# Routing with fewer steps, and a third granule of the known experts loaded ahead

## The chip, the cores and the metric

The program runs on one core of a Trainium2 chip. The metric is the device time of one execution in microseconds, the median of three runs.

## The reference

A first block (a Mamba-like mixer with a Fourier part, then a SwiGLU) is followed by a second block of two layers. Each layer of the second block has a mixer (latent attention in layer 0, pooling in layer 1), a norm, a mixture of experts and a norm. The change is about the mixture of experts (1024 tokens of 1024 numbers, 64 experts in 8 groups, hidden width 256, all fp32). Cut to it:

```python
g_sel = argmax(hf @ w_grp + b_grp)                        # one of 8 groups for each token
e_logits = (hf @ w_exp + b_exp) of the group chosen       # 8 experts
top_p, top_i = lax.top_k(softmax(e_logits), 2)
gate = softmax(g_logits)[g_sel] * top_p / sum(top_p)
expert = g_sel * 8 + top_i                                # 2048 pairs of token and expert
...
hb = jax.nn.silu(xb @ w1[e]) * (xb @ w3[e])               # the rows of each expert
y = hb @ w2[e]
out = zeros.at[tok].add(y * gate)
```

## The kernel before

**Experts, windows and turns.** `routing` counts the tokens of each expert and ranks the experts by their counts. The ranks come out in `K.ORD` on one partition. Ranks 4w to 4w+3 are window w. The constant `C_TIE` puts experts 0 to 3 ahead of all others, so window 0 is always experts 0 to 3, the known group. `WINDOW_PASSES` gives each window one to four passes. A pass takes 32 rows of each of its four experts at once: TensorE multiplies four strips of 32 columns, one for each expert. `TURNS` is the order in which the windows are worked on: windows 10 and 11 with one pass each (turns 0 and 1), then the known window 0 with four passes (turn 2), and so on, 16 turns.

**Granules, pieces and places.** The weights of an expert are three granules: two halves of w1 and w3, and w2. Granule n = 3 * turn + g consists of four pieces, one for each expert of the window, 1 MB each. Layer 0 and layer 1 load 192 pieces each. There are 18 places of 1 MB: 13 in `moe_ring`, four in `x`, one at the top (`moe_top`). The planner `piece_places` gives every piece a place and says which granule held that place before (`FOLLOWS`). It deals first to the granules in `KNOWN`, in the order of `SEATS`, then to all others in their order of use, each time to the place that has been held longest:

```python
for n in KNOWN + tuple(n for n in range(LAST + 1) if n not in KNOWN):
    for j in range(GROUPS):
        s = min(range(len(SEATS)), key=lambda s: (held[s], s if n < FIRST_KNOWN + GRANULES else -s))
        home[n, j], follows[n, j] = SEATS[s], held[s]
```

`KNOWN` is granules 6 and 7, the first two of turn 2. Their eight pieces need no rank and are loaded before and in the routing block (`load_known`). The other ten places go to granules 0, 1 and two pieces of granule 2. The other two pieces of granule 2 follow granule 0, those of granule 3 follow granules 0 and 1, those of granule 4 follow 1 and 2, those of granule 5 follow 2 and 3, those of granule 8 follow 3 and 4. From granule 9 on, a granule's pieces follow those of four and five granules before it.

**Order of work in a layer.** One queue of SyncE (SP) issues all pieces, in their order, in L2692. Ahead of a piece it waits until TensorE is done with the granule that the piece follows: the semaphore `gd` after the first product's first half, `hm` after its second half, `ym` after the second product. Before the first piece of each turn that isn't known SP reads four ranks from `K.ORD` (L2708). A piece that waits holds up everything behind it. `AT_ONCE` are the ranked pieces that follow nothing. SP issues those in the routing block as soon as the ranks are there (`order_ok`), except the one in the top place, which it issues behind the block.

The routing block goes on, mostly on VectorE: the rank of each token within its expert, its row and pass, 16 pairs of one-hot tiles (`RO`, `BO`), which TensorE multiplies one by one (L2869), and from the product the row numbers `K.SIDX` and `K.GIDX` (L3011). ScalarE makes seven of the `BO` tiles. Then the block ends for all engines. Each reads the overflow count (L3511), and branches over the code for overflow (L3525), which does not run with these inputs.

In `ranked_experts` GpSimd then issues four gathers of rows by `GIDX` (L3080). TensorE does six matmuls of `keep_busy` (L147, three calls of a 512 column fp32 matmul in two parts), then transposes the gathered rows (L3110). After this the turns run: first product (L3131), next turn's transposes, transposes of h (L3146), second product (L3183). Each product waits until all four pieces of its granule have landed.

Of the kernel before, what the change touches and what calls it, by code (L numbers as in the profile page):

```python
# [68 lines left out]
SEATS = (0, 1, 2, 3, 9, 10, 11, 8, 4, 5, 12, 14, 6, 7, 15, 16, 13, 17)  # L69
# [7 lines left out]
C_TAB = C_TIE + 64  # L77
C_CAP = C_TAB + 64
C_COL = C_CAP + 64
C_W = C_COL + 2  # L80

# [5 lines left out]
def constant_table():  # L87
# [26 lines left out]
    t[:, C_TAB:C_TAB + NE] = np.array(FIRST_PASS)[e // GROUPS] * P + 32 * (e % GROUPS) + 8192 * (passes - 1)  # L114
    t[:, C_CAP:C_CAP + NE] = 32 * passes
    t[:NE, C_COL] = tie
    t[:NE, C_COL + 1] = e
    return t
# [2538 lines left out]
KNOWN = (FIRST_KNOWN, FIRST_KNOWN + 1)  # L2657
# [132 lines left out]

def routing(nc, K, A, layer, tag, R):


    ps, cst = K.ps, K.cst
    br, xe, r_, Ak, AS = R.br, R.xe, R.r_, R.Ak, R.AS
    with ExitStack() as ctx:
        def sb(n, s, d=F32):
# [3 lines left out]
        rk, ok_, sl, ge, d_ = (sb(n, [P, 2, NT]) for n in ("rk", "ok", "sl", "ge", "d"))  # L2801
        one_f = sb("one_f", [NE, P])
        vrow, G2, R1, TV, TC, DVM, OC = (sb(n, [NE, NE]) for n in ("vrow", "G2", "R1", "TV", "TC", "DVM", "OC"))
        cc, vcol, rankc, vc, capc, dc, ovc, ovs, oec = (sb(n, [NE, 1]) for n in ("cc", "vcol", "rankc", "vc", "capc", "dc", "ovc", "ovs", "oec"))
        om = sb("om", [NE, 8])
        Vrow = sb("Vrow", [P, NE])
        vi, ri, sbi, cpi, osi, hii = (sb(n, [P, 2, NT], I32) for n in ("vi", "ri", "sbi", "cpi", "osi", "hii"))
        sbf, cpf, osf, hif = (sb(n, [P, 2, NT]) for n in ("sbf", "cpf", "osf", "hif"))
        one, before = sb("one", [P, P], BF16), sb("before", [P, P], BF16)
        sli, rwi, bli = (sb(n, [P, 2, NT], I32) for n in ("sli", "rwi", "bli"))  # L2810
        rwf, blf, nbl = sb("rwf", [P, 2, NT]), sb("blf", [P, 2, NT]), sb("nbl", [P, 2, NT])
        ntk = sb("ntk", [P, 2 * NT])
        RO = [sb(f"RO{i}", [P, P]) for i in range(4)]
        BO = [sb(f"BO{i}", [P, NB]) for i in range(4)]
        vt, v0 = sb("vt", [P, NB]), sb("v0", [P, NB])
        BA = [sb(f"BA{n}", [P, NB]) for n in range(7)]
        exd, rmm, oh_ok, tmm, ones_ok = (K.sem(tag + n) for n in ("exd", "rmm", "oh_ok", "tmm", "ones"))
        before_ok, cmm, block_ok, act_ok = (K.sem(tag + n) for n in ("before_ok", "cmm", "block_ok", "act_ok"))
        by_act = range(3, 2 * NT, 2)
        rank_ok, order_mm, order_ok, v_ok, v_mm, oe_ok, eo_mm = (K.sem(tag + n) for n in (  # L2820
            "rank_ok", "order_mm", "order_ok", "v_ok", "v_mm", "oe_ok", "eo_mm"))

        with nc.Block() as block:
            @block.sync
            def _(sp):
                load_known(sp, K, A, layer, 7, 8)
                sp.wait_ge(order_ok, 1)
                first = ranked(sp, K, TURNS[0])
                for n, j in AT_ONCE:
                    if n < GRANULES:  # L2830
                        load_piece(sp, K, A, layer, n, j, first[j], K.g_in[n % AHEAD])

            @block.gpsimd
            def _(pool):
                pool.memset(one[:, :], 1.0).then_inc(ones_ok, 1)
                pool.memset(one_f[:, :], 1.0)
                pool.tensor_copy(before[:, :], cst[:, C_SUP:C_SUP + P]).then_inc(before_ok, 1)

            @block.tensor
            def _(pe):  # L2840
# [11 lines left out]
                for t in range(NT - 1):  # L2852
                    last = pe.matmul(ps[2][:, (t + 1) * NE:NT * NE].rearrange("p (t e) -> p t e", e=NE), one[:, :],
                                     AS[:, t:t + 1, :].to_broadcast([P, NT - 1 - t, NE]), start=False, stop=t == NT - 2)
                last.then_inc(cmm, 1)
# [3 lines left out]
                pe.wait_ge(v_ok, 1)  # L2859
                pe.matmul(ps[1][:, 0:NE], one_f[:, :], DVM[:, :], start=True, stop=True)  # L2860
                pe.matmul(ps[0][0:NE, NE:NE + 1], cst[0:NE, C_UP:C_UP + NE], ovc[:, :], start=True, stop=True)
                pe.matmul(ps[0][0:1, 2 * NE:2 * NE + 1], ovc[:, :], one_f[:, 0:1], start=True, stop=True).then_inc(v_mm, 1)
                pe.wait_ge(oe_ok, 1)
                pe.matmul(ps[5][0:1, 0:NE], one_f[:, 0:1], OC[:, :], start=True, stop=True).then_inc(eo_mm, 1)
                for n in range(2 * NT):
                    pe.wait_ge(oh_ok, n + 1)
                    if n in by_act:
                        pe.wait_ge(act_ok, by_act.index(n) + 1)
                    pe.matmul(ps[6][:, 0:NB], RO[n % 4][:, :], BO[n % 4][:, :], start=n == 0, stop=n == 2 * NT - 1).then_inc(tmm, 1)  # L2869

            @block.scalar
            def _(act):
# [3 lines left out]
                for xg in gather_buffers(K):  # L2876
                    act.activation(xg.rearrange("p (k n) -> p k n", n=P), cst[:, C_ID:C_ID + P].unsqueeze(1).to_broadcast([P, KD, P]), ACT.Copy, scale=0.0)
                act.wait_ge(block_ok, 1)
                for i, n in enumerate(by_act):
                    act.activation(BA[i][:, :], cst[:, C_IOTA:C_IOTA + NB], ACT.Abs, bias=nbl[:, n // NT, n % NT:n % NT + 1])  # L2880
                act.drain()
                for i, n in enumerate(by_act):
                    if n >= 4:
                        act.wait_ge(tmm, n - 3)
                    act.activation(BO[n % 4][:, :], BA[i][:, :], ACT.Relu, scale=ntk[:, n:n + 1], bias=cst[:, C_TOK + n:C_TOK + n + 1]).then_inc(act_ok, 1)

            @block.vector
            def _(dve):
# [3 lines left out]
                dve.tensor_single_scalar(ntk[:, :], cst[:, C_TOK:C_TOK + 2 * NT], -1.0, ALU.mult)  # L2892
# [5 lines left out]
                dve.drain()  # L2898
                dve.tensor_scalar(G2[:, :], vrow[:, :], vcol[:, 0:1], None, ALU.is_gt)
                dve.drain()  # L2900
                dve.tensor_reduce(rankc[:, :], G2[:, :], AX.X, ALU.add)
                dve.drain()
                dve.tensor_scalar(R1[:, :], iota(NE)[0:NE], rankc[:, 0:1], None, ALU.is_equal).then_inc(rank_ok, 1)
                dve.drain()
                dve.tensor_tensor(TV[:, :], R1[:, :], cst[0:NE, C_TAB:C_TAB + NE], ALU.mult)
                dve.tensor_tensor(TC[:, :], R1[:, :], cst[0:NE, C_CAP:C_CAP + NE], ALU.mult)
                dve.drain()
                dve.tensor_reduce(vc[:, :], TV[:, :], AX.X, ALU.add)
                dve.tensor_reduce(capc[:, :], TC[:, :], AX.X, ALU.add)
                dve.drain()  # L2910
                dve.tensor_tensor(dc[:, :], cc[:, :], capc[:, :], ALU.subtract)
                dve.tensor_scalar(DVM[:, :], cst[0:NE, C_ID:C_ID + NE], vc[:, 0:1], None, ALU.mult)
                dve.drain()
                dve.tensor_scalar(om[:, :], cst[0:NE, C_THR:C_THR + 8], dc[:, 0:1], None, ALU.is_lt)
                dve.drain()
                dve.tensor_reduce(ovc[:, :], om[:, :], AX.X, ALU.add)
                dve.drain()
                dve.tensor_single_scalar(ovs[:, :], ovc[:, :], 32768.0, ALU.mult)
                dve.drain()
                dve.scalar_tensor_tensor(out=DVM[:, :], in0=cst[0:NE, C_SUP:C_SUP + NE], scalar=ovs[:, 0:1], in1=DVM[:, :], op0=ALU.mult, op1=ALU.add).then_inc(v_ok, 1)  # L2920
                dve.wait_ge(order_mm, 1)
                dve.tensor_copy(K.ORD[:, :], ps[4][0:1, 0:NE]).then_inc(order_ok, 1)
# [3 lines left out]
                for k in range(2):  # L2926
                    dve.tensor_tensor(b3[k], Ak[k][:, :, :], ps[2][:, :].rearrange("p (t e) -> p t e", e=NE), ALU.mult)
                dve.drain()
                for k in range(2):
                    dve.tensor_reduce(rk[:, k, :], b3[k], AX.X, ALU.add)  # L2930
                dve.wait_ge(v_mm, 1)
                dve.tensor_copy(Vrow[:, :], ps[1][:, 0:NE])
                dve.tensor_copy(oec[:, :], ps[0][0:NE, NE:NE + 1])
                dve.tensor_copy(K.EO[:, OVER:OVER + 1], ps[0][0:1, 2 * NE:2 * NE + 1])
                dve.drain()
                for k in range(2):
                    dve.tensor_tensor(b3[k], Ak[k][:, :, :], Vrow[:, :].unsqueeze(1).to_broadcast([P, NT, NE]), ALU.mult)
                dve.tensor_scalar(OC[:, :], iota(OVER)[0:NE], oec[:, 0:1], None, ALU.is_ge).then_inc(oe_ok, 1)
                dve.drain()
                for k in range(2):  # L2940
                    dve.tensor_reduce(ok_[:, k, :], b3[k], AX.X, ALU.add)
                dve.drain()
                dve.tensor_copy(vi[:, :, :], ok_[:, :, :])
                dve.tensor_copy(ri[:, :, :], rk[:, :, :])
                dve.drain()
                dve.tensor_single_scalar(sbi[:, :, :], vi[:, :, :], 8191, ALU.bitwise_and)
# [68 lines left out]
def ranked_experts(nc, K, A, layer, tag, ctx, E):  # L3015
# [58 lines left out]
    def gpsimd(pool):  # L3074
        def gather(q):
            if q >= MAIN:
                return
# [1022 lines left out]
```

## Time and profile before

| what | us |
|---|---|
| median of three runs | 3280.99 (3271.0 to 3282.21) |
| the profiled execution | 3282.73 |
| its span, first to last instruction | 3280.9 |
| TensorE busy | 2813.0 (86%) |
| VectorE busy | 1559.1 (48%) |
| ScalarE busy | 940.7 (29%) |
| GpSimd busy | 322.1 (10%) |

Times in the profile count from the span's start. The expert stage of layer 0 lies from about 2050 to 2560 us, that of layer 1 from about 2710 to 3220 us; their routing is ahead of them. "SPq" rows are issues of transfers, not the transfers. The DMA share of a window is the mean busy share of the core's 16 DMA engines. "[1.81 <-DMA ...]" at the end of a row is idle time of the engine ahead of it and what ended it.

### The profile page before, as it was taken

How to read it: one execution, taken by the hardware profiler on the slowest of the kernel's cores; microseconds unless marked ns; L12 is line 12 of the kernel's file. 1: busy time of each engine (PE TensorE's matmuls, PEld its weight loads, DVE VectorE, ACT ScalarE, POOL GpSimd, SP SyncE). 2: the span in 40 equal slices, each digit the busy share in tenths (PEclk: the TensorE clock that was granted, in tenths of full speed). 3: DMA queues.
4: the chain of work that ended last, by engine and by line, in shares of the span. 5: the costliest groups of instructions: out<-in, count | busy, mean ns of one | idle time of the engine just before them, and what ended most of it. 6: DMA issues, size and time to landing. Idle time of an engine off the chain costs nothing. (4 is left out here: it accounts for less than half of the span.)

```text
span 3280.9 us, 43057 instructions
## 1 busy us (share of the span) xinstructions
PE 2813.0 (86%) x16709; PEld 1832.8 (56%) x16709; DVE 1559.1 (48%) x2502; ACT 940.7 (29%) x1565; POOL 322.1 (10%) x388
## 2 busy tenths in 40 slices
PE   5999879897999999999999997698878766988785
PEld 3678778575888878865555576233222552333231
DVE  3148868558777766764555556011111571111114
ACT  6112322244322324444333432011001451111014
POOL 0000045300000000120101000111100001111100
PEclk8999989898999999999999997899999978999897
DMA  7511100212322338550000125899999759999996
GB/s 290 204 56 38 65 14 1 116 52 77 109 97 96 109 107 276 189 178 7 7 7 4 52 94 209 366 399 424 424 423 416 268 200 378 399 424 424 423 415 254
DMA packets 196700, 663.63 MB, mean 202 GB/s; under 512 B 42039, under 2 KB 83070, under 8 KB 142734
## 3 DMA queue, kind: packets, MB, share of 16 engines
q1 hardware_dynamic: 178062, 627.26, 49.0%
q0 software_dynamic: 18432, 33.60, 2.7%
q8 instruction: 133, 2.18, 0.3%
q14 instruction: 73, 0.60, 0.1%
HBM read 614.36 MB, written 79.95 MB: 212 GB/s over the span
## 5 line engine op out<-in xcount | busy, mean ns | idle before, releaser
L3131 PE MATMUL psum<-moe_ring,hreg 128*32 128x512 f32 x2976 | 482.8, 633 | 90.1 <-DMA moe_ring<-in_moe_w 48.2
L3131 PEld LDWEIGHTS psum<-moe_ring,hreg 128*32 128x32 f32 x2976 | 146.6, 116 | 386.4 <-issue 319.7
L3131 PE MATMUL psum<-x,hreg 128*32 128x512 f32 x896 | 319.8, 650 | 13.4 <-DMA moe_ring<-in_moe_w 13.4
L3237 DVE TENSOR_TENSOR ex_hb<-ex_sil,psum 128x256 f32<-128x256 f32 x64 | 27.0, 422 | 577.9 <-ACT ex_sil L3210 577.9
L3183 PE MATMUL psum<-moe_ring,hreg 128*32 128x512 f32 x1344 | 221.9, 599 | 16.6 <-issue 14.6
L1351 PE MATMUL psum<-gu_hi,x1r 128*128 128x512 f32 x712 | 226.6, 394 | 7.9 <-DVE x1r L1478 3.8
L1704 PE MATMUL psum<-dn_op 128*128 128x512 f32 x924 | 212.7, 393 | 4.3 <-DVE dn_op L1799 4.3
L1704 PEld LDWEIGHTS psum<-dn_op 128*128 128x128 f32 x924 | 175.3, 190 | 41.7 <-DVE dn_op L1799 5.1
L3210 ACT ACTIVATE ex_sil<-psum 128x256 f32<-128x256 f32 x64 | 24.6, 385 | 566.8 <-PE psum L3131 566.8
L1351 PE MATMUL psum<-gu_hi,gu_er 128*128 128x512 f32 x504 | 158.5, 389 | 0.0
L1351 PEld LDWEIGHTS psum<-gu_hi,x1r 128*128 128x128 f32 x712 | 135.4, 190 | 37.8 <-DVE gu_lo L1474 7.4
L3250 DVE COPY ex_y<-psum 128x512 f32<-128x512 f32 x64 | 44.3, 692 | 219.7 <-PE psum L3183 192.7
L3183 PE MATMUL psum<-x,hreg 128*32 128x512 f32 x528 | 137.4, 600 | 5.6 <-DMA moe_ring<-in_moe_w 3.7
L1351 PE MATMUL psum<-gu_lo,x1r 128*128 128x512 f32 x356 | 140.0, 393 | 0.0
L3183 PEld LDWEIGHTS psum<-moe_ring,hreg 128*32 128x32 f32 x1344 | 68.4, 111 | 118.8 <-issue 117.7
L2400 DVE TENSOR_REDUCE at_nmx<-psum 128x1 f32<-128x896 f32 (+7 forms) x128 | 96.6, 755 | 56.9 <-PE psum L2292 56.9
L3217 ACT ACTIVATE ex_y<-psum 128x512 f32<-128x512 f32 x64 | 38.3, 598 | 286.7 <-PE psum L3183 256.3
L3080 POOL DMA_INDIRECT hreg<-xrow,GIDX x64 | 64.9, 1015 | 558.4 <-PE psum L3110 487.5
L683 DVE SCALAR_TENSOR_TENSOR pj_acc<-pj_pad,pj_cw,pj_acc 128x1024 f32<-128x1024 f32 x84 | 107.9, 1285 | 12.1 <-issue 10.3
L2408 DVE COPY x<-psum 128x512 f32<-128x512 f32 (+3 forms) x128 | 74.9, 585 | 76.1 <-PE psum L2304 76.1
L1351 PEld LDWEIGHTS psum<-gu_hi,gu_er 128*128 128x128 f32 x504 | 94.6, 188 | 19.6
L3131 PE MATMUL psum<-moe_top,hreg 128*32 128x512 f32 x224 | 104.6, 622 | 0.0
(643 smaller groups left out, 5893.3 us busy)
## 6 DMA issues: line engine op xcount, KB each, us to landing
moe_ring<-in_moe_w SPq DMA_DIRECT2D x256, 1024.0 KB, 19.2
x<-in_moe_w SPq DMA_DIRECT2D x96, 1024.0 KB, 21.6
moe_top<-in_moe_w SPq DMA_DIRECT2D x24, 1024.0 KB, 21.0
x<-in_w_down SPq DMA_DIRECT2D x77, 256.0 KB, 3.0
x<-midrow SPq DMA_DIRECT2D x77, 256.0 KB, 3.5
XF<-in_w_ada SPq DMA_DIRECT2D x16, 1024.0 KB, 6.2
moe_ring<-yrow SPq DMA_DIRECT2D x16, 1024.0 KB, 10.2
xrow<-x SPq DMA_DIRECT2D x24, 512.0 KB, 3.5
```

The source lines that it names most:

```text
L683: last = dve.scalar_tensor_tensor(out=acc[s][:, :, :], in0=pad[s][:, :, tap:tap + ROW], scalar=w, in1=acc[s][:, :, :], op0=ALU.mult, op1=A ...
L1351: last = pe.matmul(ps[4 * (u % 2) + BANK[i]][:, :], weight(u, i, w)[:, k, :], x[i][:, k, :], start=k == 0 and n == 0, stop=k == 3 and n == 2)
L1704: last = pe.matmul(product(x, j), op[:, m, j * P:(j + 1) * P], op[:, w, :], start=p == 0 and z == 0, stop=p == NPAIR - 1 and z == 2)
L2400: dve.tensor_reduce(nmx[:, p % 2, i:i + 1], bank(n)[:, 0:(t + 1) * P], AX.X, ALU.max, negate=True).then_inc(mx, 1)
L2408: dve.tensor_copy(PT[w][:, 0:k, (t % 4) * P:(t % 4 + 1) * P], ps[4][:, 0:k * P].rearrange("p (k q) -> p k q", q=P)).then_inc(tv, 1)
L3080: pool.indirect_dma_start(xg[q % NG], None, K.xrow, bass.IndirectOffsetOnAxis(ap=K.GIDX[:, q:q + 1], axis=0), bounds_check=L - 1, oob_is_e ...
L3131: last = pe.matmul(ps[i][r, :], xT[i][:, k, r], place[HOME[n, j]][:, kk * 512:(kk + 1) * 512], start=k == 0, stop=k == KD - 1)
L3183: last = pe.matmul(ps[bank_pair(q)[h]][r, :], hT[i][:, kk, r], place[HOME[n, j]][:, kk * D + h * 512:kk * D + (h + 1) * 512], start=kk == ...
L3210: act.activation(sil[q % 2][:, :], ps[q - start[x]][:, 0:DE], ACT.Silu).then_inc(sild, 1)
L3217: act.activation(ysb[q % NY][:, 0:512], ps[bank_pair(q)[0]][:, :], ACT.Copy).then_inc(ya, 1)
L3237: dve.tensor_tensor(hb[i][:, :], sil[q % 2][:, :], ps[i][:, DE:2 * DE], ALU.mult).then_inc(hbd, 1)
L3250: dve.tensor_copy(ysb[q % NY][:, 512:1024], ps[bank_pair(q)[1]][:, :]).then_inc(yv, 1)
```

## The change

Five things change. (1) `KNOWN` has a third granule, granule 8, and `SEATS` is dealt anew. Twelve known pieces are loaded ahead, four more in the routing block. Six places are left for ranked pieces: granule 0 and two pieces of granule 1. The planner's rule is the same, and it now says that the last two pieces of granule 1 and the first two of granule 2 follow granule 0, the last two of granule 2 and the first two of granule 3 follow granule 1, and so on up to granule 5, whose pieces follow granules 3 and 4. From granule 9 on nothing changes. (2) Routing finds place, cap and rank of a token with one coded product instead of two, builds all `BO` tiles in three wide operations, and multiplies in bf16; the parts for overflow move to a function of their own that runs only with overflow. (3) The first four gathers stand in the routing block. (4) `keep_busy(pe, K, 0, 3)` ahead of turn 0 is gone. (5) Memory of the router's results is given back after the branch.

```diff
-SEATS = (0, 1, 2, 3, 9, 10, 11, 8, 4, 5, 12, 14, 6, 7, 15, 16, 13, 17)
+SEATS = (0, 1, 2, 3, 9, 10, 11, 8, 4, 5, 6, 7, 12, 14, 15, 16, 13, 17)
...
-KNOWN = (FIRST_KNOWN, FIRST_KNOWN + 1)
+KNOWN = (FIRST_KNOWN, FIRST_KNOWN + 1, FIRST_KNOWN + 2)
...
+def gather(pool, K, q, place, sem):
+    pool.indirect_dma_start(place, None, K.xrow, bass.IndirectOffsetOnAxis(ap=K.GIDX[:, q:q + 1], axis=0),
+                            bounds_check=L - 1, oob_is_err=False).then_inc(sem, 16)
...
-                load_known(sp, K, A, layer, 7, 8)
+                load_known(sp, K, A, layer, 7, 12)
...
-                pool.memset(one_f[:, :], 1.0)
                 pool.tensor_copy(before[:, :], cst[:, C_SUP:C_SUP + P]).then_inc(before_ok, 1)
+                pool.tensor_copy(numbers[:, :], cst[:, C_IOTA:C_IOTA + P]).then_inc(numbers_ok, 1)
+                pool.wait_ge(zeroed, 4)
+                pool.wait_ge(gidx_ok, 1)
+                for q, xg in enumerate(gather_buffers(K)):
+                    gather(pool, K, q, xg, K.ga[q])
...
+                pe.matmul(ps[2][:, :].rearrange("p (t e) -> p t e", e=NE), code[:, :],
+                          ranked_at[:, :].unsqueeze(1).to_broadcast([P, NT, NE]), start=False, stop=True).then_inc(cmm, 1)
...
-                    if n in by_act:
-                        pe.wait_ge(act_ok, by_act.index(n) + 1)
-                    pe.matmul(ps[6][:, 0:NB], RO[n % 4][:, :], BO[n % 4][:, :], start=n == 0, stop=n == 2 * NT - 1).then_inc(tmm, 1)
+                    last = pe.matmul(ps[6][:, 0:2 * MAIN], RO[:, n, :], BV[:, n, :, :].rearrange("p v b -> p (v b)"),
+                                     start=n == 0, stop=n == 2 * NT - 1)
+                last.then_inc(tmm, 1)
...
+                dve.tensor_tensor(BO[:, :, :], iota(MAIN).unsqueeze(1).to_broadcast([P, 2 * NT, MAIN]),
+                                  blf[:, :].unsqueeze(2).to_broadcast([P, 2 * NT, MAIN]), ALU.is_equal)
...
+                for v in range(2):
+                    last = dve.tensor_tensor(BV[:, :, v, :], BO[:, :, :],
...
+                for n in range(2 * NT):
+                    dve.tensor_scalar(RO[:, n, :], numbers[:, :], rwf[:, n:n + 1], None, ALU.is_equal).then_inc(oh_ok, 1)
...
-        for q in range(NG + passes[0]):
-            gather(q)
+        for q in range(NG, NG + passes[0]):
+            rows(q)
...
-        keep_busy(pe, K, 0, 3)
         turn_x(0)
...
         with nc.If(overflow > 0):
+            overflow_routing(nc, K, f"or{layer}_", R)
             experts(nc, K, A, layer, f"ov{layer}_", MAIN, OVER, [K.sem(f"ov{layer}_w{s}") for s in range(4)], 0)
```

## Rows read from the trace of the kernel before

**Rows 1.** The page's slices of the span, 40 equal ones, DMA's busy tenths

```profile
DMA  7511100212322338550000125899999759999996
```

**Rows 2.** Windows: busy us of PE, PEld, DVE, ACT, POOL; PEclk, DMA share, GB/s

```profile
2065.00:2073.00 8.00, 7.17 (x56) 3.12 (x58) 0.69 (x1) 1.88 (x2) 0.99 (x1) 0.95 0.05 12
2076.00:2108.00 32.00, 18.45 (x110) 5.11 (x109) 2.23 (x4) 1.74 (x4) 2.00 (x2) 0.79 1.01 421
2160.00:2166.00 6.00, 6.00 (x64) 2.20 (x60) 1.13 (x2) 0.94 (x2) 1.89 (x2) 1.00 0.58 197
2180.00:2520.00 340.00, 284.02 (x2412) 104.28 (x2408) 46.67 (x78) 34.16 (x65) 40.24 (x40) 0.94 1.01 423
```

**Rows 3.** Timeline of SP's queue: start, us, line, issue, count; both layers

```profile
2072.50 3.60 SPq L2692 DMA_DIRECT2D moe_ring<-in_moe_w  x3
...
2085.17 0.85 SPq L2692 DMA_DIRECT2D moe_ring<-in_moe_w  x2
...
2095.25 0.33 SPq L2692 DMA_DIRECT2D moe_ring<-in_moe_w  x1
...
2107.60 0.81 SPq L2692 DMA_DIRECT2D moe_ring<-in_moe_w  x2
...
2163.32 2.05 SPq L2692 DMA_DIRECT2D moe_ring<-in_moe_w  x4
...
2728.73 3.60 SPq L2692 DMA_DIRECT2D moe_ring<-in_moe_w  x3
...
2739.98 0.85 SPq L2692 DMA_DIRECT2D moe_ring<-in_moe_w  x2
...
2763.44 0.81 SPq L2692 DMA_DIRECT2D moe_ring<-in_moe_w  x2
```

**Rows 4.** Timeline of TensorE: the first matmul of a granule; idle before, what ended it

```profile
2068.65 0.63 PE L3131 MATMUL psum<-moe_ring,hreg 128*32 128x512 f32 x3 [0.83 <-ACT hreg L3203]
...
2079.84 1.06 PE L3183 MATMUL psum<-x,hreg 128*32 128x512 f32 x1 [1.81 <-DMA moe_ring<-in_moe_w]
...
2089.79 1.03 PE L3131 MATMUL psum<-moe_ring,hreg 128*32 128x512 f32 x1 [4.83 <-DMA moe_ring<-in_moe_w]
...
2101.09 1.07 PE L3131 MATMUL psum<-x,hreg 128*32 128x512 f32 x2 [6.04 <-DMA moe_ring<-in_moe_w]
...
2736.14 0.62 PE L3183 MATMUL psum<-x,hreg 128*32 128x512 f32 x1 [1.88 <-DMA moe_ring<-in_moe_w]
...
2757.42 1.07 PE L3131 MATMUL psum<-x,hreg 128*32 128x512 f32 x2 [4.59 <-DMA moe_ring<-in_moe_w]
```

**Rows 5.** Timeline of VectorE in routing: where its parts begin, and its last operation

```profile
2033.23 0.21 DVE L2932 COPY ro_Vrow<-psum 128x64 f32<-128x64 f32 x1
...
2036.53 0.17 DVE L2943 CAST ro_vi<-ro_ok 128x16 int32<-128x16 f32 x1
...
2040.72 0.28 DVE L2987 TENSOR_SCALAR ro_RO<-cst,ro_rwf 128x128 f32<-128x128 f32 x1
2040.92 0.32 DVE L2989 TENSOR_SCALAR ro_BO<-cst,ro_blf 128x96 f32<-128x96 f32 x1
...
2050.10 0.21 DVE L3011 TENSOR_SCALAR GIDX<-SIDX 128x96 int32<-128x96 int32 x1
...
2709.54 0.21 DVE L3011 TENSOR_SCALAR GIDX<-SIDX 128x96 int32<-128x96 int32 x1
```

**Rows 6.** Timeline of GpSimd: the first and the last of layer 0's four gathers

```profile
2052.39 1.22 POOL L3080 DMA_INDIRECT hreg<-xrow,GIDX  x1 [26.27 <-issue]
...
2056.52 0.99 POOL L3080 DMA_INDIRECT hreg<-xrow,GIDX  x1 [0.30 <-issue]
```

**Rows 7.** Line 3525, the branch over the overflow code: ns min/median/max, TensorE's queue

```profile
L3525 PEldq COMPARE_BRANCH  x2: 5787/6384/6980, 2051.2 to 2710.5; - x2
```

**Rows 8.** Timeline of TensorE: keep_busy behind the branch, both layers

```profile
2062.66 4.29 PE L147 MATMUL psum<-cst 128*128 128x512 f32 x6 [13.55 <-issue]
...
2717.51 4.64 PE L147 MATMUL psum<-cst 128*128 128x512 f32 x6 [9.16 <-issue]
```

## What the change does to the time, predicted

> **What bounds the kernel now.** I read the page first. Its slices of the span show two long stretches with the transfer engines at 9 tenths, slices 27 to 31 and 34 to 39 [rows 1]: the two expert stages, which I call layer 0 and layer 1. The windows then say what ends last in them: from 2180 to 2520 us the DMA share is 1.01 at 423 GB/s, while TensorE is busy 284 of 340 us [rows 2]. A stage is 192 pieces of 1 MB, so a piece costs 2.48 us of a full queue. There the queue sets the end, and a queue that starts late ends late.
>
> The reader should next look for the places where the queue is empty. Two windows show them: 2065 to 2073 us has share 0.05, and 2160 to 2166 us has 0.58 [rows 2]. In the first, all 18 places are full and TensorE has not yet given one back. In the second, they are full again: TensorE works through turn 2, the known group with its four passes, and only the end of that turn's granule 8 frees the four places whose refills go out at 2163.32 [rows 3]. From granule 4's end (SP's issue at 2107.60) to that point TensorE alone decides: transposes for four passes, then granules 5 to 8, which have all landed. So the whole stream behind 2163 us hangs on the moment granule 4 is done, and that moment hangs on how fast turns 0 and 1 go round. This is the place to price the change, not the share of the whole stage.
>
> How turns 0 and 1 go now: SP's rows [rows 3] and TensorE's rows with what ended their idle time [rows 4]. Granule 0 starts at 2068.65 and its release lets SP issue at 2072.50, 3.85 us later. Granule 2 waits for the two pieces issued at that moment and starts at 2079.84, so two pieces into an empty queue cost 7.34 us from issue to use; layer 1 has the same pair at 2728.73 and 2736.14, 7.41 us. From TensorE's start to SP's next issue one step took 5.33 us (2079.84 to 2085.17), 5.46 (2089.79 to 2095.25) and 6.51 (2101.09 to 2107.60), in layer 1 3.84 (2736.14 to 2739.98) and 6.02 (2757.42 to 2763.44). From the release of granule 0 to that of granule 4: 35.1 us in layer 0 and 34.7 in layer 1, with the queue full throughout (2076 to 2108 us, share 1.01) [rows 2 to 4].
>
> **Known granule loaded ahead.** It adds no place and no byte. Before, 8 known and 10 ranked pieces fill the 18 places, after, 12 and 6. The queue is done with all 18 before TensorE frees one, in both: four more known pieces take 4 x 2.48 = 9.9 us and four ranked ones fewer wait for the ranks. Nothing is gained there, since turn 2 never waits for granule 8 now.
>
> What it takes away is depth. The ten ranked places hold granules 0, 1 and half of 2. The six hold granule 0 and half of 1. By the planner's rule every later piece then follows one of the granule just before it or the one before that: granule 1's last two pieces follow granule 0, granule 2's last two follow granule 1, 3's follow 2, and 4's follow 3. Each granule n+1 can start only when two pieces issued at the release of n have landed. That is four round trips in a row, each 7.4 us of landing and one step of TensorE. Other work inside the trip (transposes of the next rows, the gate, the transposes of h) lies under the 7.4.
>
> A step's length depends on the wait ahead of it. After waits of 1.8 and 1.9 us it took 5.33 us in one layer and 3.84, all at the high clock, in the other; after waits of 4.6 us and more it took 5.46, 6.51 and 6.02 [rows 3, 4]. The window 2076 to 2108 shows a granted clock of 0.79, a mix of the two levels, 1.2 and 2.4 GHz [rows 2]. The new waits are about 7 us, but granule 2's, behind the work on h, is some 3. I take 5.33 for granule 2 and 6.0 for granules 1, 3 and 4: 4 x 7.4 + 5.33 + 18.0 = 52.9 us against 35.1 and 34.7. The loop costs 17.8 us in layer 0 and 18.2 in layer 1. The Trainium skill (TensorE: Matmul & The Clock Gate, "HAM oscillation") says that where the work on a tile is shorter than the wait for the next, each tile starts at the low clock. The three steps behind the longer waits agree, the 3.84 us step does not; by that rule all four would take 6.51, and the sum would be 5.4 us higher over both layers. I keep the mixed value.
>
> **Shorter routing.** The stretch from 2033.23 to 2036.53 (the second pair of products with ranks, 3.3 us) goes; the chain of small integer operations from 2036.53 to 2040.72 (4.2 us) shrinks from some eleven dependent levels to five, 2.3 us less; the one-hot loop and the tail, 2040.72 to 2050.10 (9.4 us), in which VectorE keeps step with TensorE's four buffers, become three operations on 128x512 (bounded by the 3.3 us that four such and their copies took: 2.5), 16 of 0.20 to 0.28 us, 3.2 to 4.5, and a tail of 1.3 [rows 5]. Saved: 3.3 + 2.3 + (9.4 - 2.5 - 3.2 - 1.3) = 8.0 us; bounds 6.5, with the one-hots at 0.28, and 9. The row numbers are ready at 2042.3 rather than 2050.3, in layer 1 at 2701.75 rather than 2709.75. The ranks come as now to within half a microsecond, and the queue is busy with known pieces then.
>
> **Gathers moved in front of the branch, keep_busy gone.** Four gathers take GpSimd from 2052.39 to 2057.5, 1.3 us each [rows 6]. They now stand inside the routing block, so its end waits 5.2 us for them: 2047.6. Behind it every engine reads the overflow count and branches. For TensorE that branch takes 5.8 to 7.0 us [rows 7]. From the row numbers to the first matmul after the branch it is now 12.35 us in layer 0 (2050.31 to 2062.66) and 7.76 in layer 1 (2709.75 to 2717.51) [rows 5, 8]; layer 0 has a second pause behind the branch. With 6.7 (the branch alone) to 12.35 behind 2047.6, TensorE's transposes start between 2054.3 and 2060.0; middle 2057.1. In layer 1: 2707.05 + 7.76 to 12.35, I take 2716.0. The rows have landed by then. The Trainium skill (Runtime: NRT & Kernel Launch, "Instruction fetch mechanics") says that a taken branch to code outside the window must fetch it before going on. The 5.8 and 7.0 us agree; it gives no other sum.
>
> keep_busy was 4.29 us [rows 8], all of it ahead of the first transposes in layer 0, partly under the gathers in layer 1. Its going is in the starts above, but granule 0 then meets the low clock: 6.0 us, not 3.85. With 1.7 to 2.2 us from the last keep_busy to granule 0 (2066.95 to 2068.65 now) [rows 4, 8]: layer 0's first release is at 2057.1 + 2.2 + 6.0 = 2065.3, 7.2 us earlier than 2072.50; layer 1's at 2716.0 + 2.2 + 6.0 = 2724.2, 4.5 earlier.
>
> The code for overflow is jumped over; its edits cost nothing.
>
> **The sum.** Layer 0: -7.2 + 17.8 = +10.6. Layer 1: -4.5 + 18.2 = +13.7. Together +24.3 on the profiled execution's 3282.7 us, so 3307.0. The median shown, 3281.0, lies 1.7 below that execution: 3305.3, I say 3305. All of it reaches the end, because the queue stood empty at granule 8 in both layers and is full ever after.
>
> Bounds: the earliest starts (2054.3, 2714.8), 1.7 us, all steps at the high clock (3.85, then four of 7.34 + 3.84): -12.7 + 9.6 and -8.4 + 10.0, that is -1.5. The latest starts (2060.0, 2719.4), 2.2, 6.51 throughout: -3.8 + 20.6 and -0.6 + 21.0, that is +37. So 3279 to 3318.
>
> **The rivals.** (1) The clock stays high or the head starts early: the trips are there but cheap. For: layer 1's step of 3.84. Against: the three slow ones. 3281 to 3295; 0.16. (2) Faster: the stage is bound by bytes through the queue, so the 9.9 us of known pieces moved ahead of the ranks come off each layer: 3281.0 - 19.8 = 3261. For it: share 1.01. It decides if the queue does not run dry at granule 8. Against: it does, 0.58 at 2160 to 2166. 0.06. (3) Slower still: the low clock on every step and the second pause behind the branch in both layers, 3318 and more; 0.08. The forecast, 3295 to 3318, has 0.70.
>
> Half a per cent, 16 us, is about what can be told from no change. Faster is rival 2 and a sliver of 1: 0.07. Within half a per cent (up to 3297): most of 1, 0.14. Slower: 0.79. The range 3286 to 3318 leaves out rival 2, the edge of 1 and rival 3. The forecast's own range is 3295 to 3318.
>
> **What would show it.** In the profile after: row numbers near 2042, granule 0's release near 2065; then in turns 0 and 1 SP's issues in fours, 12 to 14 us apart, TensorE's starts ended by the transfer each time, and a DMA share near 0.75 where it was 1.01; granule 4's release near 2118. Turn 2's end at granule 8 should again meet an empty queue, 44 to 45 us after granule 5. If the share stays at 1.0 through turns 0 and 1, the depth was enough and I am wrong; if the stream behind turn 2 ends no later although granule 4 is late, the queue had slack that I did not see.

## The result, and the profile after

The changed kernel takes 3325.62 us (median of four runs, 3323.09 to 3327.6); the kernel before took 3281.6 us (median of four, 3271.0 to 3285.44). The ratio is 1.0139, 95% interval 1.0127 to 1.0151: slower by 44 us, where 24 were forecast, and 8 us above the forecast's range of 3295 to 3318. The direction and the loop of four trips were right; the head of the stage was not. The profiled execution has a span of 3325.8 us, 44.9 more than before.

The page's slices, TensorE's clock and the DMA share, to be read against [rows 1]:

```profile
PEclk9999899898999999999999995899999867999998
DMA  7511200222333347530000307899999567899996
```

The two expert stages begin in slices 25 and 33. In layer 1 the DMA digits rise slowly, 5, 6, 7, 8, before the 9s of the full queue come in slice 36; before, a 9 stood in slice 34 already. The clock dips to 5 and to 6 in slices 25 and 33.

The rows below show times from the span's start. Where the text compares two kernels, it counts from the end of the operation that writes the ranks (`K.ORD`), at 2026.13 us here and at 2030.77 before. Of these 4.6 us, 4.4 come from ahead of the routing block, where the program is the same: over the ten profiled executions of this document the point lies anywhere between 2023.3 and 2030.8. VectorE's timeline in layer 0, the ranks and the last two operations of the routing:

```profile
2025.92 0.21 DVE L2921 CAST ORD<-psum 1x64 int32<-1x64 f32 x1
...
2036.51 0.18 DVE L2972 CAST SIDX<-ro_vt 128x32 int32<-128x32 f32 x1
2036.77 0.18 DVE L2974 TENSOR_SCALAR GIDX<-SIDX 128x32 int32<-128x32 int32 x1
```

The row numbers are ready 10.83 us behind the ranks, in both layers, where it was 19.54 and 19.60: the shorter routing saves 8.7 us each time (8.0 forecast). Then the gathers. First what the transfers' view says of them between 2030 and 2060 us (count, median us from issue to landing), then their line with the least, median and greatest time to landing. Behind them come the rows of the block's end, on the line of `nc.Block()` in layer 0 (ns, start). A DRAIN is the instruction with which an engine finishes its part of a block; the next code starts when all engines are through theirs.

```profile
hreg<-xrow,GIDX POOLq DMA_INDIRECT x4, 11.8
...
L2799 POOL DMA_INDIRECT hreg<-xrow,GIDX x4: 989/998/1214, 2037.9 to 2042.0; - x4
...
DMA to landing us min/median/max: 8.4/11.8/13.3
```

```profile
L2830 PEldq DRAIN  x1: 290/290/290, 2035.4 to 2035.4; - x1
L2830 DVEq DRAIN  x1: 190/190/190, 2036.8 to 2036.8; - x1
L2830 POOLq DRAIN  x1: 16274/16274/16274, 2039.2 to 2039.2; - x1
```

This is the row of the case. All other engines are at the block's end by 2037. GpSimd's own drain begins at 2039.24 and ends 16.27 us later, at 2055.51. The last gather was issued at 2042.04 and landed 13.3 us later, at 2055.3. GpSimd's own work on it was over by 2043.0, so 12.5 us of the drain hold nothing but flight. The block doesn't end when the gathers are issued, it ends when they have landed. The last of the weight pieces issued at the ranks lands at 2055.0, so the gathers fly beside them. In layer 1 the drain takes 13.59 us (2723.0 to 2736.6), and the last gather lands at 2736.4. Then the branch over the overflow code, on VectorE's queue and on TensorE's (ns least, median, greatest):

```profile
L3592 DVEq COMPARE_BRANCH  x2: 72/75/78, 2056.4 to 2737.2; - x2
L3592 PEldq COMPARE_BRANCH  x2: 3575/3944/4314, 2056.4 to 2737.3; - x2
```

SP's queue: the issues that follow a release, of granules 0 to 4 and 8 in layer 0 and of granules 0 and 4 in layer 1. They answer to [rows 3]:

```profile
2070.14 0.33 SPq L2699 DMA_DIRECT2D moe_ring<-in_moe_w  x1
...
2083.87 0.33 SPq L2699 DMA_DIRECT2D moe_ring<-in_moe_w  x1
...
2097.58 0.33 SPq L2699 DMA_DIRECT2D moe_ring<-in_moe_w  x1
...
2111.92 0.33 SPq L2699 DMA_DIRECT2D moe_ring<-in_moe_w  x1
...
2125.22 0.33 SPq L2699 DMA_DIRECT2D moe_ring<-in_moe_w  x1
...
2183.22 2.08 SPq L2699 DMA_DIRECT2D moe_ring<-in_moe_w  x4
...
2753.07 0.33 SPq L2699 DMA_DIRECT2D moe_ring<-in_moe_w  x1
...
2807.97 0.33 SPq L2699 DMA_DIRECT2D moe_ring<-in_moe_w  x1
```

TensorE's timeline in layer 0, the first transposes and the first matmul of granules 0 to 5, with the idle time ahead and what ended it, against [rows 4]:

```profile
2060.76 1.97 PE L3167 MATMUL psum<-cst,hreg 128*128 128x128 f32 x8 [25.08 <-issue]
...
2063.56 1.03 PE L3188 MATMUL psum<-moe_ring,hreg 128*32 128x512 f32 x1 [0.83 <-issue]
...
2077.36 1.06 PE L3188 MATMUL psum<-x,hreg 128*32 128x512 f32 x1 [7.44 <-DMA x<-in_moe_w]
...
2091.13 1.07 PE L3240 MATMUL psum<-x,hreg 128*32 128x512 f32 x2 [5.16 <-DMA x<-in_moe_w]
...
2106.17 1.03 PE L3188 MATMUL psum<-x,hreg 128*32 128x512 f32 x1 [8.81 <-DMA x<-in_moe_w]
...
2119.11 1.07 PE L3188 MATMUL psum<-x,hreg 128*32 128x512 f32 x2 [7.39 <-DMA x<-in_moe_w]
...
2132.93 0.62 PE L3240 MATMUL psum<-x,hreg 128*32 128x512 f32 x1 [1.29 <-DMA x<-in_moe_w]
```

And the windows of the loop, of the wait for granule 8's end, and of the full queue behind it, against [rows 2]:

```profile
2070.00:2125.00 55.00, 25.41 (x139) 6.59 (x140) 2.23 (x4) 1.58 (x3) 2.00 (x2) 0.69 0.77 312
2178.00:2184.00 6.00, 6.00 (x60) 2.21 (x56) 1.38 (x2) 1.20 (x2) 1.78 (x2) 1.00 0.30 114
2200.00:2540.00 340.00, 283.31 (x2404) 103.67 (x2400) 46.68 (x78) 34.16 (x65) 40.24 (x40) 0.94 1.01 423
```

The reader should see a ping-pong. SP issues, 7.2 to 8.6 us later TensorE starts, 5.8 to 6.5 us later SP issues again; the queue is in use 0.77 of the time, TensorE 0.46, neither is the bound, and the clock granted is 0.69. Each wait is ended by the transfer. The four trips take 55.1 us in layer 0 and 54.9 in layer 1, where 35.1 and 34.7 passed between the same releases. Behind granule 8 the stream is as it was, 1.01 and 423 GB/s, only later. So the time went where the empty places of [rows 2] had pointed: into the way to granule 8's end.

The balance, by SP's issues, in us behind the ranks:

| | granule 0 released | 0 to 4 | 4 to 8 | granule 8 released |
|---|---|---|---|---|
| layer 0 before / after | 41.7 / 44.0 | 35.1 / 55.1 | 55.7 / 58.0 | 132.5 / 157.1 |
| layer 1 before / after | 38.6 / 43.1 | 34.7 / 54.9 | 55.7 / 58.0 | 129.0 / 156.0 |

Layer 0 loses 24.6 us and layer 1 loses 27.0. From that come off the 4.6 us by which this execution wrote its ranks earlier, and 2.0 behind granule 8: 45.0, and the spans differ by 44.9.

### The profile page after: what moved, and what is told of

Read it like the earlier page. It is cut to its first block and busy times, and to the rows that moved or that the text cites. A ratio compares the mean times of both kernels' runs of the same rounds, so it can differ in the third digit from the quotient of the medians.

```text
span 3325.8 us, 42817 instructions
## 1 busy us (share of the span) xinstructions
PE 2799.6 (84%) x16655; PEld 1809.6 (54%) x16657; DVE 1544.6 (46%) x2438; ACT 930.4 (28%) x1537; POOL 322.3 (10%) x388
## 5 line engine op out<-in xcount | busy, mean ns | idle before, releaser
L3188 PE MATMUL psum<-moe_ring,hreg 128*32 128x512 f32 x2880 | 486.0, 624 | 83.8 <-DMA moe_ring<-in_moe_w 41.2
L3188 PE MATMUL psum<-x,hreg 128*32 128x512 f32 x960 | 328.0, 678 | 52.7 <-DMA x<-in_moe_w 47.2
L3240 PE MATMUL psum<-moe_ring,hreg 128*32 128x512 f32 x1328 | 229.0, 604 | 16.6 <-issue 15.2
L3266 ACT ACTIVATE ex_sil<-psum 128x256 f32<-128x256 f32 x64 | 24.6, 385 | 606.4 <-PE psum L3188 606.4
L3240 PE MATMUL psum<-x,hreg 128*32 128x512 f32 x560 | 144.5, 640 | 13.8 <-DMA x<-in_moe_w 13.0
L3188 PEld LDWEIGHTS psum<-x,hreg 128*32 128x32 f32 x960 | 79.2, 123 | 108.9 <-issue 69.4
L3188 PE MATMUL psum<-moe_top,hreg 128*32 128x512 f32 x256 | 125.4, 646 | 0.0
L3167 PE MATMUL psum<-cst,hreg 128*128 128x128 f32 x512 | 72.4, 285 | 56.9 <-issue 46.5
## 6 DMA issues: line engine op xcount, KB each, us to landing
moe_ring<-yrow SPq DMA_DIRECT2D x16, 1024.0 KB, 10.8
```

The source lines that it names most:

```text
L3167: last = pe.transpose(ps[4 + h][:, k * P:(k + 1) * P], xg[q % NG][:, (4 * h + k) * P:(4 * h + k + 1) * P], ident)
L3188: last = pe.matmul(ps[i][r, :], xT[i][:, k, r], place[HOME[n, j]][:, kk * 512:(kk + 1) * 512], start=k == 0, stop=k == KD - 1)
L3240: last = pe.matmul(ps[bank_pair(q)[h]][r, :], hT[i][:, kk, r], place[HOME[n, j]][:, kk * D + h * 512:kk * D + (h + 1) * 512], start=kk == ...
L3266: act.activation(sil[q % 2][:, :], ps[q - start[x]][:, 0:DE], ACT.Silu).then_inc(sild, 1)
```

## The experiments

Each kernel ran with the kernel before beside it on the same chip. The first four shared their runs of before (median 3282.39 us), the last four theirs (3281.05 us). The two questions were: what are depth, routing and the place of the gathers worth one by one, and is it the landing that the block's end waits for? Where a run moves gathers, the waits and gathers of the overflow code, which doesn't run, are changed to match; those lines are left out below.

**Depth alone.** The kernel before, with the third known granule.

```diff
-SEATS = (0, 1, 2, 3, 9, 10, 11, 8, 4, 5, 12, 14, 6, 7, 15, 16, 13, 17)
+SEATS = (0, 1, 2, 3, 9, 10, 11, 8, 4, 5, 6, 7, 12, 14, 15, 16, 13, 17)
-KNOWN = (FIRST_KNOWN, FIRST_KNOWN + 1)
+KNOWN = (FIRST_KNOWN, FIRST_KNOWN + 1, FIRST_KNOWN + 2)
-                load_known(sp, K, A, layer, 7, 8)
+                load_known(sp, K, A, layer, 7, 12)
```

> The kernel before with only the third known granule and the new SEATS: routing, gathers and keep_busy as before. Theory 1 (depth): with six ranked places each of four granules waits for two pieces issued at the release of the one before, so release 0 to release 4 takes 52 to 56 us instead of 35 in both layers, and granule 5 starts cold; 3318 to 3328 us. Theory 2 (head: the loss comes from the late start behind the gathers and from the missing keep_busy): 3281 to 3290 us. Theory 3 (transfer queue bound by bytes, the known pieces are a gain): 3261 to 3275 us.

Measured: 3319.09 us, ratio 1.0115 (1.0098 to 1.0132). The way from release 0 to release 4 is 54.1 and 54.0 us. Four more pieces known ahead cost 36.7 us; all that they may have gained is 0.2 and 1.8 us at granule 0's release. `SEATS` goes with the third granule in every run, so the order of the places was not tried apart; what ends each wait is the landing of a piece, as above.

**Depth undone.** The changed kernel with two known granules and the `SEATS` of before.

```diff
-KNOWN = (FIRST_KNOWN, FIRST_KNOWN + 1, FIRST_KNOWN + 2)
+KNOWN = (FIRST_KNOWN, FIRST_KNOWN + 1)
...
-                load_known(sp, K, A, layer, 7, 12)
+                load_known(sp, K, A, layer, 7, 8)
```

> The changed kernel with two known granules and the old SEATS; shorter routing, gathers in the routing block and no keep_busy stay. Theory 1 (depth): release 0 to release 4 is back at 35 to 37 us; only the head is later than before, by 2 to 5 us a layer, so 3281 to 3293 us. Theory 2 (head): nothing much comes back, 3315 to 3326 us.

Measured: 3289.78 us, ratio 1.0022 (1.0011 to 1.0032). The loop is back at 33.9 and 34.6 us, and still the kernel isn't faster than before, though its routing is 8.7 us shorter twice: granule 0 is released 44.5 and 48.5 us behind the ranks (41.7 and 38.6 before). In layer 1 the last gather is issued at 2699.6 and lands at 2714.7, 15 us later; nine ranked pieces were issued ahead of it, and six of them hadn't landed yet. The drains take 18.2 and 18.0 us, and the first transposes start no earlier than before (36.6 us behind the ranks where it was 36.0, in layer 1 35.5 where it was 32.8): the saving is lost whole by then. The rest of the loss lies in granule 0, which starts at the low clock, and in layer 1 has a pause of 1.6 us besides.

**Gathers behind the branch.** The changed kernel, its gathers where they stood before.

```diff
-                pool.wait_ge(zeroed, 4)
-                pool.wait_ge(gidx_ok, 1)
-                for q, xg in enumerate(gather_buffers(K)):
-                    gather(pool, K, q, xg, K.ga[q])
...
-        for q in range(NG, NG + passes[0]):
+        for q in range(NG + passes[0]):
             rows(q)
```

> The changed kernel with the first four gathers issued behind the branch again. The routing block no longer ends with GpSimd's drain (16.3 and 13.6 us in the changed kernel). If the drain was on the path: the branch starts some 18 us earlier, the first product as soon as the rows have landed, about 10 us earlier in each layer, 3303 to 3309 us in all. If the start is set by something else (places full, code behind the branch): 3320 to 3326 us.

Measured: 3308.72 us, ratio 1.0083 (1.0066 to 1.01). The block's end on GpSimd, the same line as above, both layers:

```profile
L2830 POOLq DRAIN  x2: 712/714/717, 2018.5 to 2691.5; - x2
```

0.7 us where it was 16.3 and 13.6. Granule 0 is released 33.0 and 35.6 us behind the ranks, 11.0 and 7.5 earlier; the loop stays at 55.1 and 55.2. The gathers land no sooner, the first at 2047.1, 10.7 us from its issue. But the branch now runs under their flight instead of behind it, and the start waits for the first of the four alone.

**One gather inside.** What remained open was whether the drain waits for landing, or is long for another reason of GpSimd's, for instance the issuing itself. The changed kernel with the first gather in the block and three behind the branch:

```diff
-                for q, xg in enumerate(gather_buffers(K)):
+                for q, xg in list(enumerate(gather_buffers(K)))[0:1]:
                     gather(pool, K, q, xg, K.ga[q])
...
-        for q in range(NG, NG + passes[0]):
+        for q in range(1, NG + passes[0]):
             rows(q)
```

> The changed kernel with only the first of the four gathers inside the routing block; the other three are issued behind the branch. Theory (the block ends when its gathers have landed, not when they have been issued): the first gather still lands some 8 us behind its issue, so GpSimd's drain at the block's end still takes 7 to 10 us where it took 16.3 and 13.6, granule 0 is released 6 to 9 us earlier in each layer, 3308 to 3316 us. Rival (the block's end waits only for the issuing, 1.3 us a gather): the drain takes 1 to 2 us, the release comes 14 us earlier in layer 0 and 12 in layer 1, some 3300.

Measured: 3311.93 us, ratio 1.0091 (1.0074 to 1.0107). Its drain:

```profile
L2830 POOLq DRAIN  x2: 8817/9012/9207, 2038.9 to 2715.5; - x2
```

8.8 and 9.2 us for a single gather of which GpSimd's own part is 1.2 and 1.1 us. It ends at 2047.7 in layer 0, and the gather lands at 2047.6; in layer 1 at 2724.7 and 2724.6. Granule 0 is released 36.7 and 34.3 us behind the ranks. The end of the block follows the landing of the last gather inside it, with one as with four. The rival, a drain as long as the issuing, would have been 1 to 2 us.

**Two known granules, short routing, gathers behind the branch, keep_busy kept.** Both costly parts undone:

```diff
+        keep_busy(pe, K, 0, 3)
         turn_x(0)
```

beside the edits of "Depth undone" and "Gathers behind the branch".

> The shorter routing alone: two known granules, gathers behind the branch, keep_busy ahead of turn 0 kept. Theory 1 (depth): turns 0 and 1 take 35 us from release to release as before, and the 8.7 us that routing saves start TensorE earlier; the empty stretch of the queue ahead of the first release is 10 us, so up to 8 us a layer come back: 3262 to 3272 us. If the earlier start meets pieces that have not landed: 3275 to 3282 us.

Measured: 3266.11 us, ratio 0.996 (0.9946 to 0.9974). This version beats both kernels, by 16 us the one before. SP's first release and the loop's window show how:

```profile
2056.74 3.61 SPq L2699 DMA_DIRECT2D moe_ring<-in_moe_w  x3
```

```profile
2070.00:2108.00 38.00, 25.80 (x186) 9.56 (x182) 5.00 (x8) 3.97 (x7) 5.94 (x6) 0.83 1.01 425
```

Release 0 is 29.7 us behind the ranks (41.7 before) in layer 0 and 36.2 (38.6) in layer 1, and the queue is full in the loop. (The window begins in the loop and ends behind it, release 4 is at 2094.7; from 2057 to 2095 us the share is 1.01 as well.) Of layer 0's 12.0 us, 2.9 are lost again by granule 4, since the loop starts while the ranked pieces are still arriving; granule 8 is released 9.2 and 2.9 us earlier. That makes 12 of the 16 us; most of the rest is ahead of layer 0's ranks, which this execution reached 3.7 us before the one of the kernel before.

**The same without keep_busy.**

```diff
-        keep_busy(pe, K, 0, 3)
         turn_x(0)
```

> Two known granules, the shorter routing, the four gathers behind the branch, and no keep_busy ahead of the first transposes (the run e4_two_known_behind_busy, 3266.1 us, without its keep_busy). Theory: keep_busy costs its 4.3 us where the rows have landed already and gives 2.5 us back in granule 0; the two nearly cancel, 3262 to 3270. Rival: the low clock lasts beyond granule 0 and each of the next three steps is 1 to 2 us longer, in a loop in which only one wait of 7.3 us is left: 3272 to 3282.

Measured: 3266.94 us, ratio 0.9959 (0.9944 to 0.9973). No difference: release 0 comes at 32.8 us instead of 29.7 in layer 0, but granule 8's at 123.4 in both. Here keep_busy lies under the gathers' flight (first transposes 23.9 us behind the ranks with it, 23.7 without), and what it gives back in granule 0 the queue takes again, which is full in the loop.

**The same with keep_busy and a third known granule.** `SEATS` of the changed kernel as well.

```diff
-KNOWN = (FIRST_KNOWN, FIRST_KNOWN + 1)
+KNOWN = (FIRST_KNOWN, FIRST_KNOWN + 1, FIRST_KNOWN + 2)
...
-                load_known(sp, K, A, layer, 7, 8)
+                load_known(sp, K, A, layer, 7, 12)
```

> Three known granules, the shorter routing, the gathers behind the branch, keep_busy kept: the run e4_two_known_behind_busy with the third known granule alone added. Theory: the four trips in a row cost what they cost with the old routing (3319.1 against 3282.4, 36.7 us): 3266.1 + 36.7 = 3303, range 3298 to 3310. Rival: the earlier start of the loop hides part of the trips, since the queue is still loading pieces then: below 3295.

Measured: 3305.23 us, ratio 1.0073 (1.0056 to 1.009). The loop takes 54.4 and 54.3 us. The early start hides next to nothing of the trips. So the price of depth was measured three times with different routing and gathers, as differences of ratios: 1.15% (to the kernel before), 1.17% (the changed kernel against the one with depth undone) and 1.13% (here), 37 to 38 us each.

**Matmuls in the waits.** Is it the low clock that makes a step of the loop 6.5 us long, and what is it worth? The changed kernel, with matmuls that nobody reads ahead of the waits:

```diff
+                if 0 < n < 5:
+                    keep_busy(pe, K, 1, 7)
                 pe.wait_ge(*arrival(K, n))
...
+            if x == 0:
+                keep_busy(pe, K, 1, 3)
             pe.wait_ge(*arrival(K, n))
```

> The changed kernel, but TensorE runs matmuls that nobody reads (keep_busy, some 4 to 7 us each) ahead of its waits for granules 1 to 4, so that each step can start at the high clock. Theory (each trip of the loop is 7.3 us of landing plus one step, and the step is 6.5 us because it starts at the low clock): the steps fall to some 4 to 4.5 us, the way from granule 0's release to granule 4's from 55.1 us to 45 to 48 in both layers, and the time from 3325.6 us by 14 to 20, to 3306 to 3312. Rival (the low clock is not what makes a step 6.5 us long, or the trip is longer for another reason): the loop stays at 53 us or more, 3320 to 3330.

Measured: 3315.2 us, ratio 1.0103 (1.0086 to 1.012). TensorE's timeline in layer 0, the fillers (L154) and the steps behind them, and the window of the loop:

```profile
2069.21 6.28 PE L154 MATMUL psum<-cst 128*128 128x512 f32 x14
...
2076.88 0.62 PE L3190 MATMUL psum<-x,hreg 128*32 128x512 f32 x1 [1.40 <-DMA x<-in_moe_w]
...
2088.00 0.62 PE L3244 MATMUL psum<-x,hreg 128*32 128x512 f32 x2 [2.59 <-DMA x<-in_moe_w]
...
2102.04 0.76 PE L3190 MATMUL psum<-x,hreg 128*32 128x512 f32 x1 [2.50 <-DMA x<-in_moe_w]
...
2114.90 0.62 PE L3190 MATMUL psum<-x,hreg 128*32 128x512 f32 x2 [1.31 <-DMA x<-in_moe_w]
```

```profile
2069.00:2124.00 55.00, 45.28 (x222) 17.66 (x218) 4.80 (x9) 4.35 (x8) 4.79 (x5) 0.94 0.85 340
```

Here the first matmuls of the steps take 0.62 to 0.76 us instead of 1.03 to 1.07, the clock is 0.94 instead of 0.69. The steps behind a wait of 1.3 to 1.4 us take 3.84 us (2076.88 to 2080.72, 2114.90 to 2118.74), those behind 2.5 us and more take 5.5. The trips' other half doesn't move: 7.4, 7.3, 8.5 and 7.3 us from issue to start. The loop falls from 55.1 to 49.2 us and from 54.9 to 51.6. That is less than expected (45 to 48): two of four steps still fell to the low clock in each layer; in layer 1 granule 2, behind 4.1 us of idle, started there (1.07 us a matmul) and took 6.6. The fillers brought 10 us of the 44 by the medians, 12 by the ratios. In this profile 9.2 us of it are the two loops, and another 3.5 are granule 0 of layer 1, ahead of which there is no filler and which had no pause in its middle here. So the low clock in these waits costs at least 9 us; were all eight steps 3.84 us long, it would be some 19, an estimate. The landing of the pieces, 30 us a layer, isn't touched by it and is the larger part.

## Why the prediction was wrong

**The head of the stage: the step that failed.** The step of the prediction reads "They now stand inside the routing block, so its end waits 5.2 us for them: 2047.6". The duration of the GpSimd rows [rows 6] was taken for the gathers' whole part in the block. That row ends with the issuing. The block ended 18.7 us behind the row numbers in layer 0 (2036.95 to 2055.7) and 16.0 us in layer 1, so this wait was 13.4 and 10.7 us longer than in the sum (2047.6 is 5.3 us behind its 2042.3). A second term hid part of that, by luck: from the block's end to the first transposes the sum had 9.5 and 9.0 us, with a pause behind the branch, and it took 5.1 and 4.2, since the branch was 4.3 and 3.6 us long and no pause came behind it. From the row numbers to the first transposes it took 23.8 us in layer 0 and 20.2 in layer 1, against 14.8 and 14.3 in the sum, so 9.0 and 5.9 us of error are left. Granule 0 then took 6.6 us to its release in layer 0 and 9.3 in layer 1, where 6.0 were forecast; the 9.3 hold a pause in the middle of the granule, 1.15 us of idle time for which the profile names no cause:

```profile
2746.81 1.06 PE L3188 MATMUL psum<-x,hreg 128*32 128x512 f32 x2 [1.15 <-issue]
```

The transposes ahead of granule 0 took 0.6 us more than the 2.2 forecast, and the routing saved 0.7 more than forecast. In all, granule 0's release stood 9.5 us (layer 0) and 9.0 us (layer 1) later against the ranks than the sum had it: +2.3 and +4.5 instead of -7.2 and -4.5. The runs with the gathers behind the branch and with one gather inside show the cause. The flight could have been read before the change. The line of layer 0's four gathers in the kernel before has it, least, median and greatest:

```profile
DMA to landing us min/median/max: 9.9/10.3/10.8
```

The prediction priced the gathers by the rows of their issue alone and wrote "The rows have landed by then". That was so (the last landed at 2055.3, the transposes began at 2060.76), but only because the block had waited for them.

The Trainium skill (Perfetto Trace Analysis, "DMA Instruction — SWDGE (GPSIMD)") says that the profiled end of such an instruction is the moment when GpSimd has written the descriptors, and that the movement itself isn't in it. This trace agrees: rows of 1.0 to 1.2 us, landings 8.4 to 13.3 us behind the issue. That a block's end waits for the movement is what the drains of 16.3 and 8.8 us show.

**The loop.** Right in mechanism and nearly in size: 52.9 us forecast, 55.1 and 54.9 measured. In layer 0 landing took 30.3 us over the four trips, not 29.6; the third trip, granule 3's, takes 8.4 to 8.7 us in both layers of each run with three known granules, and what makes it longer was not tried. The steps took 24.8 us (6.51, 6.45, 5.75, 6.11), not 23.3. By the Trainium skill (TensorE: Matmul & The Clock Gate, "HAM oscillation") all four start at the low clock, and at 6.51 each that would be 26.0. The trace agrees with the rule in that every first matmul of a step takes 1.03 to 1.07 us; the sum lies between. The run with matmuls in the waits shows that it is the idle time ahead that does it: with 1.3 to 1.4 us of it left, a step took 3.84.

**A fifth trip, left out.** The prediction counted four round trips and let the time from granule 4 to granule 8 stand. But granule 5's last pieces now follow granule 4. The transposes for four passes cover most of that trip: 7.7 us from SP's issue at 2125.22 to the start at 2132.93, of which 1.3 are idle and end with the transfer, 0.7 more than stood there before. Granule 5 then falls to the low clock on its way and takes some 5.3 us, 1.7 more than before. Release 4 to release 8 is 2.3 us longer in each layer.

**The rest.** Routing: 8.7 us saved, 8.0 forecast, right. keep_busy: whether its 4.3 us come off the head with the gathers inside the block was not tried. With the gathers behind the branch they don't: there it is hidden under their flight, and the run without it shows it to be worth nothing either way. All but 2.0 us of the delay reached the end, as forecast: the window at granule 8's end again has a share below 1 (0.30), and 24.6 and 27.0 us at that point are 44.9 at the end, with 4.6 us off by the earlier ranks and 2.0 off behind granule 8. The errors add up: 9.5 + 9.0 (head), 2.2 + 2.0 (loop), 2.3 + 2.3 (fifth trip), less 4.6 and 2.0, are 20.7 us, and 44.9 - 24.3 is 20.6.

**The rivals.** Rival 2, bytes as the bound, fell: the queue is at 0.77 in the loop, and the depth run is 36.7 us slower, not faster. Rival 1 (clock high, trips cheap) fell too: the landings alone are 30 of the loop's 55 us, and the fillers left them as they were. Rival 3 named the time, 3318 and more, but for another reason: its low clock did open every step (5.7 to 6.5 us), but its second pause behind the branch came in neither layer (the transposes start within 0.1 us of the branch's end), and the block's wait isn't in it.

**What was on top of it.** One part made the kernel faster, the routing, and two that were meant to help more than undid it. By the ratios: short routing with the gathers behind the branch 0.9959; gathers moved into the block 1.0022 (+0.63%, 21 us); a third granule known 1.0139 (+1.17%, 38 us).

## What to carry to other kernels

Before giving a place to data that can be loaded early, look at which work the last of the places serve: here four pieces that nobody waited for took the places that kept the transfers one granule ahead of TensorE, and each granule then paid a whole round trip. Before moving a transfer into a block, ask what the block's end waits for; an asynchronous transfer whose issue costs 1.3 us can hold all engines for as long as it flies, and that was 8 to 17 us here beside the weights. And price a wait by the landing, never by the row of the instruction that issues it.

## What the runs showed of the hardware that was not expected

- The drain that ends a block on GpSimd waits until the indirect gathers issued in it have landed: 16.3 and 13.6 us with four of them (18.2 and 18.0 with two known granules), 8.8 and 9.2 with one, 0.7 with none. Each of these drains ends 0.1 to 0.2 us behind the last landing.
- How long a gather flies goes with the pieces that are on their way. In layer 0 of the changed kernel, of depth undone and of the four runs with gathers behind the branch, issued 12 to 17 us behind the ranks, they land 8.4 to 17.2 us after their issue. With the old routing they are issued from 22 us behind the ranks: 9.9 to 10.8 us in the kernel before, with four of its 1 MB pieces still to land, 5.4 to 7.6 us with the third known granule (depth alone), with three. So an earlier gather brings less than it is moved by. No run changed the pieces and nothing else.
- TensorE's taken branch over the overflow code took 3.5 to 7.0 us in these ten kernels, on the other engines of the changed kernel 0.05 to 0.08 us. It was 3.6 to 4.4 us with four gathers in the block and 5.9 to 6.9 with the short routing and the gathers behind the branch. What makes it shorter or longer was not tried.
